# Fourteen new orders in an eight-core diffusion-transformer layer: bias first, values cast ahead of attention, two side pieces moved to VectorE, roots with epsilon, last columns in two parts

### What is the reference?

```python
shift, scale, gate = adaln_params(c, w_ada, b_ada)          # silu(c) @ w_ada + b_ada
hx = rms_norm(x, norm_w) * (1 + scale[:, None]) + shift[:, None]
px = hx @ w_in                                              # D_MODEL 1024, one combined projection
ret_k, ret_v, att_k, att_v, ret_q, ret_g, att_q, att_g, mg_ret, mg_att = split_cols(px, IN_SPLITS)
...
y_ret = rms_norm(o_f + o_b) * jax.nn.silu(gate_flat)        # retention: 4 heads, d_k 256, d_v 512
...
s = jnp.einsum('bqgrd,bkgd->bgrqk', qi, k_all) * scale      # attention: 8 heads, 2 key/value heads, 1280 keys
p = jax.nn.softmax(s, axis=-1)
y_att = (p @ v_all) * jax.nn.silu(att_g)
...
y = sigmoid(mg_ret) * (y_ret @ w_o_ret) + sigmoid(mg_att) * (y_att @ w_o_att)
out = x + gate[:, None] * (y @ w_out)
```

### Which lines change?

Nothing is computed otherwise, but for the place of epsilon and the width of the last matmuls. In the order of the kernel:

- adaLN rows: the bias matmul of the two scale blocks comes first in its group instead of last.
- The first casts of weights and inputs alternate on ScalarE and on VectorE; the first quarter of tile 1 is multiplied ahead of the second adaLN block.
- ScalarE copies the rows of scale ahead of the cast of tile 8; it casts the third key piece behind the first half of `qn`, and VectorE takes two low parts and `low_qp(0)` ahead of three key norms.
- VectorE takes the low part of the second `ag` piece ahead of the rotation of the queries.
- ScalarE casts the last `ag` piece before it waits for the loop's memory, and the attention values (`v_hi`) ahead of the queries, not behind the gates.
- In the last attention head `high_s(6)` comes ahead of `normed(7)`. The pieces `N_RG` and `N_RG + 3` leave GpSimd for VectorE, the second ahead of `gate_bias`.
- The root of the retention norm takes mean and epsilon as its scale and bias; VectorE's own step for that is gone. Some late pieces change places with the norms.
- The last projection's second 512 columns are made in two banks of 256, each multiplied, added and stored by itself.

```diff
-POOL_LO = ({N_RQ, N_RQ + 2, N_WK, N_AQ} | {n for n in range(N_GATED + 4, N_RG) if (n - N_GATED) % 3} | {N_RG}
-           | {n for n in range(N_RG + 2, N_WV) if (n - N_RG) % 2})
+POOL_LO = ({N_RQ, N_RQ + 2, N_WK, N_AQ} | {n for n in range(N_GATED + 4, N_RG) if (n - N_GATED) % 3}
+           | {n for n in range(N_RG + 4, N_WV) if (n - N_RG) % 2})
...
+        OUT_PARTS = (slice(0, W), slice(W, 3 * W // 2), slice(3 * W // 2, 2 * W))
...
-            for ch in range(2):
-                sp.wait_ge(res_done, ch + 1)
-                sp.dma_start(out[:, ch * W:(ch + 1) * W], res[:, ch * W:(ch + 1) * W]).then_inc(stored, 16)
-            sp.wait_ge(stored, 32)
+            for i, at in enumerate(OUT_PARTS):
+                sp.wait_ge(res_done, i + 1)
+                sp.dma_start(out[:, at], res[:, at]).then_inc(stored, 16)
+            sp.wait_ge(stored, 16 * len(OUT_PARTS))
...
             for half in range(2):
                 hi_kvw(N_KV, half)
-            for i in range(2):
-                high_x(i, 0)
+                high_x(half, 0)
...
+                if i == 7:
+                    c_row(2)
+                    c_row(3)
                 high_x(i + 1)
...
                 elif i == 7:
-                    c_row(2)
-                    c_row(3)
...
-            hi_w(N_WK + 2)
             for h in range(RH):
-                for half in range(2):
-                    qn_half(h, half)
+                qn_half(h, 0)
+                if h == 0:
+                    hi_w(N_WK + 2)
+                qn_half(h, 1)
...
+            hi_w(N_AG + 3)
             loop_memory_free(act)
...
-            hi_w(N_AG + 3)
+            act.copy(v_hi[:], v_raw[:]).then_inc(v_hi_done, 1)
             act.wait_ge(q_turned, 1)
...
             high_k(1)
-            act.copy(v_hi[:], v_raw[:]).then_inc(v_hi_done, 1)
...
                 elif u == 1:
                     high_s(0)
+                elif u == AH - 1:
+                    high_s(u - 1)
                 normed(u)
...
-                elif u > 1:
+                elif 1 < u < AH - 1:
                     high_s(u - 1)
...
             def root_y(h):
-                act.wait_ge(o_ms, h + 1)
-                act.activation(stat_o[:, 1, h:h + 1], stat_o[:, 1, h:h + 1], ACT.Sqrt).then_inc(o_rms, 1)
+                act.wait_ge(o_squared, h + 1)
+                act.activation(stat_o[:, 1, h:h + 1], stat_o[:, 0, h:h + 1], ACT.Sqrt, bias=eps[:], scale=1.0 / RDV).then_inc(o_rms, 1)
...
             squares_y(2)
+            root_y(2)
             high_late(9)
-            root_y(2)
             high_y(1)
-            high_late(10, 11)
+            high_late(10, 11, 12)
             squares_y(3)
-            high_late(12)
             root_y(3)
             high_y(2)
-            high_late(13, 14)
+            high_late(13, 14, 15)
             high_y(3)
-            high_late(15, 16)
+            high_late(16)
...
             ada_sum(0)
-            lo_kvw(N_KV, 0)
             ada_col(0)
             raw_x(0, 0)
-            lo_kvw(N_KV, 1)
+            lo_kvw(N_KV, 0)
             low_x(0, 0)
             raw_x(1, 0)
+            lo_kvw(N_KV, 1)
             low_x(1, 0)
...
             lo_w(N_WK + 1)
+            lo_w(N_WK + 2)
+            lo_w(N_WK + 3)
+            low_qp(0)
             norm_k(range(4, 7))
-            lo_w(N_WK + 2)
-            low_qp(0)
-            lo_w(N_WK + 3)
...
                 elif o == 10:
+                    lo_w(N_AG + 1)
                     rotate_q()
-            lo_w(N_AG + 1)
...
                 if m == SPREAD_AT + 1:
+                    lo_w(SIDE_AT[m])
                     for ch in range(2):
                         gate_bias(ch)
...
-                if m in SIDE_AT:
+                if m in SIDE_AT and m != SPREAD_AT + 1:
                     lo_w(SIDE_AT[m])
...
             def norm_y(h):
-                dve.wait_ge(o_squared, h + 1)
-                dve.tensor_scalar(stat_o[:, 1, h:h + 1], stat_o[:, 0, h:h + 1], 1.0 / RDV, EPS, ALU.mult, ALU.add).then_inc(o_ms, 1)
                 dve.wait_ge(o_rms, h + 1)
...
-            low_late(10, 11)
+            low_late(10, 11, 12)
             norm_y(3)
             gate_y(3)
             low_y(2)
-            low_late(12, 13, 14)
+            low_late(13, 14)
...
-            for ch in range(2):
-                wait_used(dve, AT[("wout", ch, 1)])
-                at = slice(ch * W, (ch + 1) * W)
-                step.then(dve.tensor_tensor(res[:, at], ps[:, 2 + ch, :], gate_bc[:, at], ALU.mult))
+            for i, at in enumerate(OUT_PARTS):
+                if i == 1:
+                    dve.wait_ge(out_done, 2)
+                else:
+                    wait_used(dve, AT[("wout", i // 2, 1)])
+                step.then(dve.tensor_tensor(res[:, at], ps[:, 2 + i, 0:at.stop - at.start], gate_bc[:, at], ALU.mult))
...
+                if n >= 2:
+                    pe.wait_ge(brow_in, 16)
+                    pe.matmul(ps[0:COLS, bank, :], inj[:], b_scale[:, (n - 2) * W:(n - 1) * W], start=True, stop=False)
                 for k in range(KT):
...
-                if n >= 2:
-                    pe.wait_ge(brow_in, 16)
-                    ins = pe.matmul(ps[0:COLS, bank, :], inj[:], b_scale[:, (n - 2) * W:(n - 1) * W], start=False, stop=True)
...
             kv_half(0, 0)
+            kv_quarter(1, 0, 0)
             ada_rows(1)
-            kv_quarter(1, 0, 0)
+            kv_quarter(1, 0, 1)
             ada_cols(1)
-            kv_quarter(1, 0, 1)
...
+            def last_columns(kh, i):
+                n, at = AT[("wout", 1, kh)], slice(i * W // 2, (i + 1) * W // 2)
+                wait_lo(pe, n)
+                return passes(ps[:, 3 + i, 0:W // 2], [(both(zT, lambda v: v[:, 4 * kh + k, :]), both(piece(n, k), lambda v: v[:, at]))
+                                                       for k in range(4)], start=kh == 0, stop=kh == 1)
+
             pe.wait_ge(zT_lo, 1)
             project(AT[("wout", 0, 0)], 2, zT)
             turn_z(1)
-            project(AT[("wout", 1, 0)], 3, zT)
+            last_columns(0, 0)
+            last_columns(0, 1).then_inc(w_used, 1)
             pe.wait_ge(zT_lo, 2)
-            for ch in range(2):
-                project(AT[("wout", ch, 1)], 2 + ch, zT)
+            project(AT[("wout", 0, 1)], 2, zT)
+            last_columns(1, 0).then_inc(out_done, 1)
+            last_columns(1, 1).then_inc(w_used, 1)
```

More of the change, by code:

```diff
@@ L230, in build_program @@
         sum_bc = sb(held, "sum_bc", [P, W])
+        eps = sb(held, "eps", [P, 1])
         with ExitStack() as a:
@@ L430, in build_program @@
                              "side_out", "side_att"))
-        o_squared, o_ms, o_rms, y_done, y_turned, yT_hi, yT_lo = (
-            sem(n) for n in ("o_squared", "o_ms", "o_rms", "y_done", "y_turned", "yT_hi", "yT_lo"))
+        o_squared, o_rms, y_done, y_turned, yT_hi, yT_lo = (
+            sem(n) for n in ("o_squared", "o_rms", "y_done", "y_turned", "yT_hi", "yT_lo"))
         x_own_in, z_done, z_turned, zT_hi, zT_lo, res_done, stored = (
@@ L677, in _ @@
             step = Steps(pool, pool_step)
+            pool.memset(eps[:], EPS)
             pool.memset(nw_wide[:], 0.0).then_inc(zeroed, 1)
@@ L1764, in ada_rows @@
                     ins = pe.matmul(ps[COLS * g:COLS * (g + 1), bank, :], c_wide[:, k, :], ada_block(n)[:, k, :],
-                                    start=k < 4, stop=k >= 4 and (g > 0 or n < 2))
+                                    start=k < 4 and (g > 0 or n < 2), stop=k >= 4)
                     if m == 0 and k == 3:
                         keep_busy(8)
-                if n >= 2:
-                    pe.wait_ge(brow_in, 16)
-                    ins = pe.matmul(ps[0:COLS, bank, :], inj[:], b_scale[:, (n - 2) * W:(n - 1) * W], start=False, stop=True)
                 ins.then_inc(ada_used, 1)
```

### Where does the old version spend its time?

One profiled execution on the slowest core, in us unless ns is written; L12 is line 12 of the kernel. 1 busy time (PEld: TensorE's weight loads), 2 busy tenths in 40 slices (PEclk: granted clock), 3 DMA queues, 4 the chain that ended last, 5 costly groups with the idle time before them and its releaser, 6 DMA issues.

```text
span 449.1 us, 5398 instructions; the slowest of 8 cores (445.9 to 449.1 us)
## 1 busy us (share of the span) xinstructions
PE 422.3 (94%) x2094; PEld 337.3 (75%) x2094; DVE 301.5 (67%) x299; ACT 282.6 (63%) x391; POOL 166.1 (37%) x109
## 2 busy tenths in 40 slices
PE   1899999999999999999988999899999999999896
PEld 1457777688779888887867986787888888878664
DVE  1336636699854599299765544488766655998985
ACT  4278995647852863451899846789735650977750
POOL 2000004164794459154057600459657790000000
PEclk9989999999999999999999999999999999999999
DMA  7999852085764105504664375584474786999921
GB/s 197 333 304 326 306 197 107 0 278 192 234 242 157 54 0 188 187 1 142 246 223 146 140 269 182 199 250 151 145 254 163 246 292 201 315 334 347 350 92 48
DMA packets 18192, 90.22 MB, mean 201 GB/s; under 512 B 2411, under 2 KB 3947, under 8 KB 9206
## 3 DMA queue, kind: packets, MB, share of 16 engines
q1 hardware_dynamic: 17856, 89.76, 58.7%
q10 hardware_dynamic: 310, 0.11, 0.1%
HBM read 87.24 MB, written 2.62 MB: 200 GB/s over the span
## 4 chain that ended last, share of the span: by engine, by line
PE 66%; DVE 15%; ACT 10%; issue 4%; DMA 3%; SPq 0%; DVEq 0%; ACTq 0%
PE ps L1709 48%; PE ps L2061 12%; DVE w_lo L1222 5%; PE ps L1721 4%; ACT w_hi L783 4%; DMA w_raw<-stream_dram 3%; ACT soft L1072 1%; PE ps L1764 1%; DVE p_lo L1603 1%; DVE w_lo L1228 1%; DVE own_raw L1290 1%; DVE xs L1292 1%; DVE opT_raw L1582 1%; DVE opT_raw L1573 1%; ACT soft L1096 1%
## 5 line engine op out<-in xcount | busy, mean ns | idle before, releaser
L1222 DVE TENSOR_TENSOR w_lo<-w_raw,w_hi 128x2048 fp32r<-128x2048 f32 x43 | 108.2, 2538 | 6.6 <-ACT w_hi L783 6.6
L783 ACT CAST w_hi<-w_raw 128x2048 fp32r<-128x2048 f32 x56 | 105.8, 1910 | 10.0 <-PE ps L1709 7.4
L690 POOL TENSOR_TENSOR w_lo<-w_raw,w_hi 128x2048 fp32r<-128x2048 f32 x13 | 62.0, 4767 | 118.6 <-ACT w_hi L783 118.6
L1709 PE MATMUL ps<-w_hi,own_hi 128*128 128x512 f32 x120 | 48.7, 406 | 2.9 <-DVE w_lo L1222 1.3
L1709 PE MATMUL ps<-w_hi,own_lo 128*128 128x512 f32 x120 | 46.9, 391 | 0.0
L1709 PE MATMUL ps<-w_lo,own_hi 128*128 128x512 f32 x120 | 46.8, 390 | 0.0
L766 POOL TENSOR_TENSOR hn_lo<-hn_raw,hn_hi 128x512 fp32r<-128x512 f32 x20 | 34.0, 1719 | 23.9 <-ACT hn_hi L1137 23.9
L1709 PE MATMUL ps<-w_hi,hx_hi 128*128 128x512 f32 x80 | 33.3, 417 | 2.4 <-DVE hx_lo L1306 2.4
L1709 PE MATMUL ps<-qp_hi,hx_hi 128*128 128x512 f32 (+1 forms) x88 | 32.6, 371 | 0.0
L1709 PE MATMUL ps<-qp_lo,hx_hi 128*128 128x512 f32 (+1 forms) x88 | 32.5, 370 | 0.0
L1709 PE MATMUL ps<-qp_hi,hx_lo 128*128 128x512 f32 (+1 forms) x88 | 32.5, 370 | 0.0
(11 more groups left out here) (256 smaller groups left out, 992.4 us busy)
## 6 DMA issues: line engine op xcount, KB each, us to landing
w_raw<-stream_dram SPq DMA_DIRECT2D x62, 1024.0 KB, 6.6
ada<-ada_dram SPq DMA_DIRECT2D x8, 1024.0 KB, 18.2
xh<-tokens_dram SPq DMA_DIRECT2D x10, 512.0 KB, 11.5
hn_raw<-tokens_dram SPq DMA_DIRECT2D x16, 256.0 KB, 3.1
c_rows<-xh SPq DMA_DIRECT2D x2, 512.0 KB, 3.3
cT_rows<-xh SPq DMA_DIRECT2D x2, 512.0 KB, 3.6
xs<-cT_rows SPq DMA_DIRECT2D x2, 512.0 KB, 3.9
hn_raw<-c_rows SPq DMA_DIRECT2D x4, 256.0 KB, 6.0
```

The source lines that it names most:

```text
L690: pool.tensor_tensor(w[SLOT[n]][1][:], w_raw(n), w_high(n).bitcast(F32), ALU.subtract).then_inc(w_lo_pool, 1)
L783: act.copy(w_high(n), w_raw(n)).then_inc(w_hi, 1)
L1222: dve.tensor_tensor(w[SLOT[n]][1][:], w_raw(n), w_high(n).bitcast(F32), ALU.subtract).then_inc(w_lo_dve, 1)
L1709: ins = pe.matmul(out, stat[a], mov[b], start=start and k == 0 and i == 0, stop=stop and k == len(terms) - 1 and i == 2)
```

### What were the times without the change?

| | |
|---|---|
| time, median of 3 runs | 452.39 us (451.64 to 452.97) |
| profiled execution, own time | 450.9 us |
| its span (slowest core) | 449.1 us |
| TensorE busy | 422.3 us (94%) |
| VectorE / ScalarE / GpSimd busy | 301.5 / 282.6 / 166.1 us |
| first matmul starts at | 7.35 us |
| TensorE idle for `p_lo` of VectorE, units | 0.5 us |
| TensorE idle for `sT_lo` of VectorE, attention | 0.6 us |
| TensorE idle for `w_lo` of GpSimd, last attention head | 0.8 us |
| TensorE idle for `c_row` (ScalarE, L864), at 87 us | 0.6 us |
| TensorE idle for `z` of VectorE (L1683), at 430 us | 0.5 us |

### What happened to the run time?

Change in run time: -0.59%.

The changed kernel took 449.26 us (median of 6 runs, 448.90 to 449.57), the kernel before 451.70 us in 6 runs beside it: a ratio of 0.9941, 95% interval 0.9926 to 0.9955, 2.4 us less. Forecast were 6.2 us less.

A forecast was written before the change was run, and what follows sets the result against it. TensorE was taken as the bound, busy 422.3 of 449.1 us, leaving only idle time to win. The terms summed to 8.0 us, 6.2 kept after returning waits: 446.2 us predicted, range 443.4 to 449.6.

The forecast's parts named there:

- Bound of the kernel: Whole kernel: TensorE is busy 422.3 of 449.1 us, so only its 26.8 us of idle time can be won.
- The early cast of the values: Before attention's first exponential: the 2.34 us cast moves into ScalarE's idle time, shortening TensorE's 2.6 us wait; 2.2 us gained.
- The start: adaLN and first casts: bias matmul moves into the block's wait, alternating casts shorten a 1.8 us wait; 0.6 us gained.
- The other terms: Everything but the values' cast: start 0.6, scale rows 0.6, low-part waits 2.5, attention's end with p_lo 1.3, kernel's end 0.8 us.
- scale rows: Rows of scale, copied on ScalarE: they come earlier; 0.6 us gained.
- key pieces: Waits for low parts of key pieces, second ag piece and late pieces, most of 4.4 us: 2.5 us gained together.
- second `ag` piece: Its low-part wait shares one term with the key pieces and late pieces: 2.5 us gained together.
- from the first head to the units: End of attention (0.6 + 0.8 us) and p_lo (0.5 us): 1.3 us gained.
- at the end: Last projection: two steps of 0.70 and 0.69 us on 512 columns become two on 256, smaller store follows; 0.8 us gained.
- VectorE's two added side pieces: Two added low parts, 2.5 us each: with late adaLN columns, over 9 us of new TensorE waits would mean 455 us.
- deduction of 1.8 us: Some waits return on another engine, above all in the retention heads, where VectorE is nearly full: 8.0 us cut to 6.2.

### Why the gain was 2.4 us and not 6.2 us

**Bound of the kernel.** The prediction took TensorE's idle time as all there was to win. Right: TensorE is busy 424.0 of 447.7 us, and what was won and lost are waits of TensorE and, which it had not counted, matmuls at the lower clock, 1.2 GHz, behind a long wait.

**The early cast of the values, the main cause.** The prediction had ScalarE's 2.34 us cast move into idle time and give 2.2 us. Between the second time that TensorE transposes keys and the first head that it transposes, the cast did: 9.7 us passed instead of 11.9. That the size came out is partly luck. Of TensorE's two waits of 1.3 us for exponentials, both counted on, only the first went; a wait of 0.6 us for the head's gate went with it. The step that failed is that the cast was taken as ScalarE's alone. It also releases GpSimd's low part of the values, 5.7 us long, which had started at 227 us and cost VectorE 1.0 us there (one low part took 3.27 instead of 2.28 us). In the changed kernel it starts at 207 us, one microsecond ahead of VectorE's two low parts of the `ag` pieces, and these, which read both operands from SBUF as GpSimd does, took 9.03 instead of 4.48 us. TensorE waited 3.08 us for the first of them and ran on at 1.2 GHz, which cost 1.7 us more: 4.76 us lost, 2.2 won back, a net loss of 2.5 to 2.7 us on every core instead of a gain of 2.2. With the cast alone put back, the stretch from the transposition of the queries to that of the first head took 21.96 us on four cores at full clock, as in the kernel before, against 24.49 us. The 4.7 us between a gain of 2.2 and a loss of 2.5 us are more than the whole gap between 6.2 and 2.4 us. This price is shown in the stage; the whole time of the kernel with the cast put back was not measured at full clock.

**It is the two engines' overlap, not VectorE's order.** With GpSimd's low part held back and VectorE's order left as changed, VectorE's pair took 4.48 us again and the wait for the `ag` pieces went. TensorE's lead counts too, though: in the changed kernel it transposes the queries 0.9 us after the pair has begun, in the kernel before 1.8 us, so it comes to the wait earlier; how much of the price hangs on that was not measured. The pair lost 4.55 us to the 4.69 us of GpSimd's instruction that lay over it, so VectorE all but stood still, while GpSimd's instruction took its usual 5.66 us. The Trainium skill, page "SBUF — State Buffer", section "Who interferes with whom", says that a VectorE instruction with two inputs in SBUF contends with a GpSimd instruction that reads SBUF, and that whichever starts first holds the shared ports for its whole length. The traces agree: on a core where VectorE's pair started 0.34 us ahead of GpSimd (the bias matmul last, the rest of the change kept), GpSimd's instruction lasted 7.44 us, longer by about what was left of the pair's first low part (2.28 less 0.34 us), and the pair took 9.95 us.

**The start.** The prediction had the bias matmul move into the wait for the first adaLN block. The step failed: the bias rows, the seventh small transfer of ScalarE's queue, land later than that block's first part. The bias started between 11.3 and 13.3 us, behind waits of 1.8 to 3.6 us, where the block had started at 10.3 to 11.5 us in the kernel before; it held the whole block back, and its two matmuls took 1.88 us there instead of 1.04. On the core that ended last, keys and values started at 25.14 us instead of 22.70. With the bias last and the rest of the change kept they started at 20.2 to 22.6 us, and of two kernels that differ by the bias order alone, the one with it last took 2.6 us less (475.17 against 477.75 us). The slowest core sets the time, and it lost more: on the core that ended last, new waits at 34 to 38 us (1.15 us for a tile to be turned and 0.58 us for a low part) were followed by 4 us in which a mean of 0.58 of the clock was granted. That stretch, which the other core with a mean clock of 0.992 had too, took a further 1.2 us against a core that had the same waits without it. That the late start led to this stretch was not shown: some cores with the bias last had it too.

**The other terms.** By places, and as the mean of the eight cores: 0.7 us were gained up to the transposition of the queries (start, scale rows, key pieces, second `ag` piece), 2.6 us lost in the stage of the early cast, and 4.8 us gained behind it (4.3 to 5.3 us), 2.9 us in all. So all but the cast gave 5.5 us, where the prediction had 5.8 us (its 8.0 less the 2.2 of the cast). The first part differs most between cores: 3.3 us were gained on core 0, which had waited 3.8 us for adaLN blocks before (the others 1.6 to 2.5 us), and 2.1 us lost on the core that now ends last. From the slowest core before (449.1 us) to the slowest now (447.7 us), the three parts are 0.8 us lost, 2.6 us lost and 4.9 us gained. On core 0 the part behind the early cast is 1.5 us from the first head to the units (forecast 1.3), nothing in the units, 2.4 us in the retention heads, and 0.5 us at the end (forecast 0.8). VectorE's two added side pieces cost nothing that the units show. The prediction's deduction of 1.8 us for waits that come back sat in the wrong place: the retention heads gave none back.

### What carries over to other kernels?

An instruction that is moved earlier takes its followers along: list what each of its semaphores releases, and look at what the other engines do at the new time, GpSimd and VectorE above all when both read two tensors from SBUF. A wait of 3 us on TensorE is priced with the slow matmuls behind it, here 1.7 us. Before an operand is used earlier, read when it lands on the slowest core, not how small it is.

### What did the runs show of the hardware?

GpSimd's 5.7 us subtraction, both operands in SBUF, cost VectorE's subtractions of the same kind nearly as much as it lay over them, wherever it was put: 4.55 us for 4.69 us of overlap (pair 4.48 to 9.03 us), 4.96 for 5.09 (one alone, 2.28 to 7.24 us, GpSimd held until the first half of the keys was done), 3.98 for 4.11 (2.28 to 6.26 us, held until the second half), 0.99 for 1.13 (2.28 to 3.27 us, the kernel before). Holding it back only chose the victim. VectorE's subtractions with one operand in PSUM, wholly under a GpSimd subtraction of a weight piece, kept their 1.49 us.

The same edit changed its sign with TensorE's lead over VectorE. With 0.81 granted up to the stage and into it, the early cast shortened the stage by 1.2 us (21.2 against 22.4 us): the slower matmuls gave VectorE the time that it had lost. In the changed kernel at full clock it lengthened the stage by 2.5 us. In the kernel before, slowed until 210 us and at full clock in the stage itself, it shortened it by 0.5 us (21.46 against 21.97 us).
